# First weights in four pieces, another order at the first stage's end, and rearranged merge and norm steps

### What is the reference?

```python
h = rmsnorm(x, norm_mix_pre)
proj = h @ w_in                      # RWKV-7 | short conv | attention | gates
y_a = rwkv7_time_mix(p_rwkv, ...)    # recurrence over the tokens
y_b = short_conv_mix(p_conv, conv_w)
y_c = dilated_attention_mix(p_attn)
g_a, g_b, g_c = split(sigmoid(p_gate), 3)
merged = (g_a * (y_a @ wb[:512]) + g_b * (y_b @ wb[512:1024]) + g_c * (y_c @ wb[1024:]))
x = x + rmsnorm(merged @ w_out, norm_mix_post)
h = rmsnorm(x, norm_ffn_pre)
gate, up = split(h @ w_ffn_in, 2)
x = x + rmsnorm((silu(gate) * up) @ w_ffn_out, norm_ffn_post)
```

### Which lines change?

The first slot is fetched in four pieces of 256 KB, each behind the chunk of the input that it multiplies, and the first two tiles alternate chunk by chunk. The last short product of the projection (`ws 13`) stands before the last sum of squared keys, and the share of filling before the recurrence grows from 5.0 to 7.6. The last branch's product is laid out in two column halves, each over all four row tiles; its gated sum, the transposes and the output product follow half by half. The norms multiply by the gain before the root is known and by the root afterwards, together with the residual sum. ScalarE's function tables for root and SiLU are loaded by small instructions ahead of their use.

```diff
--- before.py
+++ after.py
@@ -79,8 +79,8 @@
 N_CONSTS = 640 + SEQ
 
 
-FIRST_ORDER = [(0, (0, 1)), (1, (0, 1)), (0, (2, 3)), (1, (2, 3)), (0, (4, 5, 6, 7)), (1, (4, 5, 6, 7))]
-FIRST_SUM, LAST_SUM = 12, 14
+FIRST_ORDER = [(m, (2 * i, 2 * i + 1)) for i in range(4) for m in range(2)]
+FIRST_SUM, LAST_SUM = 13, 14
 
 
 def make_plan():
@@ -105,7 +105,7 @@
     slots += near_values + [("pv_far", 0), ("pv_far", 1), ("pv_near",)]
     slots += gate(2) + branch(2) + gate(1) + gate(0) + branch(1)
 
-    slots += branch(0) + [("m_turn",)] + [("out", i) for i in range(4)]
+    slots += branch(0) + [("m_turn", 0), ("out", 0), ("m_turn", 1)] + [("out", i) for i in range(1, 4)]
     up = lambda m: [("up", m, i) for i in range(4 if UP_WIDTH[m] == 256 else 2)]
     slots += up(0)
     for m in range(1, UPS):
@@ -157,7 +157,7 @@
                 for i in range(KEYS // P):
                     add(None, u, "turn", spec[1], i, cost=213)
             elif kind == "m_turn":
-                for a in range(4):
+                for a in (2 * spec[1], 2 * spec[1] + 1):
                     add(None, None, "m_turn", a, cost=213)
             elif kind == "f_turn":
                 for a in range(UP_WIDTH[spec[1]] // P):
@@ -215,6 +215,11 @@
             products(u, n, kind, range(4 * spec[2], 4 * spec[2] + 4), 0, width=TAIL if kind == "tail" else OWN)
         elif kind == "pair":
             products(new_unit("own", spec[1]), n, "own", range(KT), 0, tiles=2, pitch=256)
+        elif spec[0:2] == ("branch", 0):
+            i = spec[2]
+            u = new_unit(*spec[0:2 + i])
+            for k in range(4):
+                add(n, u, "wide", kind, k, k * 512, 256, i * 256, 256, k == 3, cost=430)
         elif kind in ("gate", "branch"):
             u = new_unit(kind, spec[1]) if spec[2] == 0 else units.index((kind, spec[1]))
             for i in range(2):
@@ -428,6 +433,7 @@
 
         consts_loaded, params_loaded, ups_loaded = sem("consts_loaded"), sem("params_loaded"), sem("ups_loaded")
         x_loaded = [sem(f"x_loaded_{i}") for i in range(4)]
+        first_loaded = [sem(f"first_loaded_{i}") for i in range(4)]
         raw_loaded = [sem(f"raw_loaded_{i}") for i in range(RAWS + BESIDE + len(xn_raws) + len(att_raws) + NT + 3 + len(own_raws))]
         products_done, unit_read, sums_read = sem("products_done"), sem("unit_read"), sem("sums_read")
         dve_chain, act_chain = sem("dve_chain"), sem("act_chain")
@@ -469,7 +475,7 @@
         POINTS = ["v", "toks", "mt", "x", "l1", "l2", "l3", "l4", "cross", "w", "x0", "u0", "s0", "x1", "u1", "s1"]
         GAP = {"v": 1.33, "toks": 0.0, "mt": 3.42, "x": 1.66, "l1": 2.19, "l2": 2.19, "l3": 2.19, "l4": 1.05, "cross": 1.05, "w": 0.0,
                "x0": 1.09, "u0": 1.2, "s0": 1.07, "x1": 0.9, "u1": 1.2, "s1": 1.07}
-        FILLS = [((0, "start"), 5.0)]
+        FILLS = [((0, "start"), 7.6)]
         FILLS += [((T, point), GAP[point]) for T in range(NT) for point in POINTS]
         FILLS += [((NT, "y"), 3.0), ((NT, "ystd"), 5.6)]
         whole = sum(gap for _, gap in FILLS)
@@ -514,7 +520,7 @@
             raw_prev.append(held[i])
             raw_after.append(max([free[i]] + raw_after[-1:]))
             held[i], free[i] = n, slot_end[n]
-        raw_turn = [16 * raw_of[:n + 1].count(raw_of[n]) for n in range(N_SLOTS)]
+        raw_turn = [16 * raw_of[1:n + 1].count(raw_of[n]) for n in range(N_SLOTS)]
 
         def slot_mark(n):
             return marks[slot_end[n]]
@@ -617,7 +623,8 @@
                 sp.dma_start(x_win[:, 2 * i:2 * i + 2], x_window[:, 2 * i:2 * i + 2]).then_inc(x_loaded[i], 16)
                 if i == 0:
                     sp.dma_start(params[:, 0:C_OMMU], params_in).then_inc(params_loaded, 16)
-                    load(0)
+                c = slice(512 * i, 512 * i + 512)
+                sp.dma_start(raws[raw_of[0]][:, c], weights[0][:, c]).then_inc(first_loaded[i], 16)
             load(1)
             sp.dma_start(consts[:], consts_in).then_inc(consts_loaded, 16)
             sp.dma_start(lora_up[:], lora_up_in).then_inc(ups_loaded, 16)
@@ -905,11 +912,16 @@
 
             stream(unit_end[OUT])
 
+            def load_table(function):
+
+                s.activation(small[:, 44:45], eps, function)
+
             def root(i):
 
                 act.wait_ge(z_summed, i + 1)
                 s.activation(rstd(i), ps[:, 0, i:i + 1], ACT.Sqrt, bias=eps, scale=1.0 / D).then_inc(z_root, 1)
 
+            load_table(ACT.Sqrt)
             act.wait_ge(products_done, marks[unit_end[OUT]])
             s.activation(squares, ps[:, bank(OUT)], ACT.Square, accum_out=small[:, 40:41]).then_inc(squared_z, 1)
             root(0)
@@ -918,7 +930,9 @@
                 last = s.activation(squares[:, quarter[q]], z[:, quarter[q]], ACT.Square, accum_out=small[:, 41 + q:42 + q])
             last.then_inc(squared_z, 1)
             root(1)
+            load_table(ACT.Silu)
             stream(len(steps) + 9)
+            load_table(ACT.Sqrt)
             act.wait_ge(products_done, slot_mark(N_SLOTS - 1))
             s.activation(squares, ps[:, 4], ACT.Square, accum_out=small[:, 43:44]).then_inc(squared_z, 1)
             root(2)
@@ -1077,15 +1091,10 @@
                     dve.wait_ge(sums_read, i + 1)
                     link(v.tensor_tensor(merged[:], merged[:], term[:], ALU.add))
                 else:
-                    for q in range(2):
-                        c = quarter[q]
-                        last = v.tensor_tensor(term[:, c], src[:, c], gate[:, c], ALU.mult)
-                        if q == 1:
-                            last.then_inc(sums_read, 1)
-                            dve.wait_ge(sums_read, i + 1)
-                        else:
-                            link(last)
-                        v.tensor_tensor(merged[:, c], merged[:, c], term[:, c], ALU.add).then_inc(merged_made, 1)
+                    c = quarter[i - 2]
+                    v.tensor_tensor(term[:, c], src[:, c], gate[:, c], ALU.mult).then_inc(sums_read, 1)
+                    dve.wait_ge(sums_read, i + 1)
+                    v.tensor_tensor(merged[:, c], merged[:, c], term[:, c], ALU.add).then_inc(merged_made, 1)
 
             def gate_up(u):
                 m = units[u][1]
@@ -1241,14 +1250,16 @@
                 dve.wait_ge(rstd_made, i + 1)
 
             stream(first_of_slot[S_FFN])
-            invert(0)
             dve.wait_ge(late_loaded, 32)
+            dve.wait_ge(squared_z, 1)
             for q in range(2):
                 c = quarter[q]
-                v.scalar_tensor_tensor(out=z[:, c], in0=ps[:, bank(OUT), c], scalar=rstd(0), in1=gains[:, 0, c], op0=ALU.mult,
-                                       op1=ALU.mult).then_inc(z_read, 1)
-                dve.wait_ge(z_read, q + 1)
-                v.tensor_tensor(z[:, c], z[:, c], x_own[:, c], ALU.add).then_inc(x_added, 1)
+                v.tensor_tensor(z[:, c], ps[:, bank(OUT), c], gains[:, 0, c], ALU.mult).then_inc(z_read, 1)
+            invert(0)
+            dve.wait_ge(z_read, 2)
+            for q in range(2):
+                c = quarter[q]
+                v.scalar_tensor_tensor(out=z[:, c], in0=z[:, c], scalar=rstd(0), in1=x_own[:, c], op0=ALU.mult, op1=ALU.add).then_inc(x_added, 1)
             pre = par(C_FPRE, KT).rearrange("p (c a) -> p a c", c=2)
             for q in range(2):
                 dve.wait_ge(h_turned, q + 1)
@@ -1256,11 +1267,14 @@
                                 pre[:, 2 * q:2 * q + 2].unsqueeze(3).broadcast_to((P, 2, 2, OWN)), ALU.mult).then_inc(h_kept, 1)
             invert(1)
             stream(len(steps) + 9)
+            dve.wait_ge(squared_z, 3)
+            for q in range(2):
+                last = v.tensor_tensor(f_silu[:, q], ps[:, 4, quarter[q]], gains[:, 1, quarter[q]], ALU.mult)
+            link(last)
             invert(2)
             for q in range(2):
                 c = quarter[q]
-                link(v.scalar_tensor_tensor(out=f_tok[:, q], in0=ps[:, 4, c], scalar=rstd(2), in1=gains[:, 1, c], op0=ALU.mult, op1=ALU.mult))
-                v.tensor_tensor(z[:, c], f_tok[:, q], z[:, c], ALU.add).then_inc(out_made, 1)
+                v.scalar_tensor_tensor(out=z[:, c], in0=f_silu[:, q], scalar=rstd(2), in1=z[:, c], op0=ALU.mult, op1=ALU.add).then_inc(out_made, 1)
 
 
         @block.tensor
@@ -1270,7 +1284,9 @@
 
             def emit(p):
                 kind, n, u, args, _ = steps[p]
-                if n is not None and first_of_slot[n] == p:
+                if n == 0 and args[1] % 2 == 0:
+                    pe.wait_ge(first_loaded[args[1] // 2], 16)
+                if n is not None and n > 0 and first_of_slot[n] == p:
                     pe.wait_ge(raw_loaded[raw_of[n]], raw_turn[n])
                     if kind == "tile":
                         what, k = args[0:2]
@@ -1447,6 +1463,8 @@
                     turn_rstd()
                     loras(0)
                     loras(1)
+                if j == NJ - 1:
+                    stream(A_END)
```

(3 more changed lines are left out.)

### Where does the old version spend its time?

One profiled execution on the slowest core, in us unless ns is written; L12 is line 12 of the kernel. 1 busy time (PEld: TensorE's weight loads), 2 busy tenths in 40 slices (PEclk: granted clock), 3 DMA queues, 4 the chain that ended last, 5 costly groups with the idle time before them and its releaser, 6 DMA issues.

```text
span 383.3 us, 8852 instructions; the slowest of 8 cores (371.2 to 383.3 us)
## 1 busy us (share of the span) xinstructions
PE 332.4 (87%) x3647; PEld 191.3 (50%) x3647; DVE 145.0 (38%) x334; ACT 117.6 (31%) x245; POOL 3.7 (1%) x11
## 2 busy tenths in 40 slices
PE   0998899999989979988999885898987789999962
PEld 0443434344778867977888563544322233333320
DVE  1517373434446623764046751465062020000001
ACT  2312766574730243112362041111331212000002
POOL 1000000000010000000000000000000000000000
PEclk9999888888888888888799997999998969999998
DMA  7999630303269144038578639999999999999980
GB/s 187 320 341 351 236 112 0 109 0 106 62 230 302 57 156 168 3 137 271 178 212 239 184 108 294 333 344 336 340 339 337 345 352 319 345 343 333 347 325 27
DMA packets 13159, 87.45 MB, mean 228 GB/s; under 512 B 1600, under 2 KB 1856, under 8 KB 3136
## 3 DMA queue, kind: packets, MB, share of 16 engines
q1 hardware_dynamic: 12672, 85.31, 67.2%
q0 software_dynamic: 448, 1.57, 1.3%
HBM read 86.62 MB, written 0.26 MB: 227 GB/s over the span
## 4 chain that ended last, share of the span: by engine, by line
PE 61%; DVE 11%; DMA 10%; issue 6%; ACT 6%; SPq 3%; DVEq 0%; ACTq 0%
PE ps L1305 20%; PE ps L1323 11%; DMA w_raw<-weights 10%; PE ps L1316 4%; SPq L614 3%; PE ps L1521 3%; PE ps L1361 2%; PE ps L1498 2%; PE ps L1352 2%; PE ps L1377 2%; DVE tt L1173 1%; PE ps L1488 1%; PE ps L1553 1%; PE ps L1546 1%; PE ps L1328 1%
## 5 line engine op out<-in xcount | busy, mean ns | idle before, releaser
L1305 PE MATMUL ps<-xn,w_raw 128*128 128x512 f32 x112 | 59.2, 692 | 1.8 <-DVE xn L965 1.8
L1305 PEld LDWEIGHTS ps<-xn,w_raw 128*128 128x128 f32 x112 | 24.2, 219 | 35.9 <-issue 35.9
L1305 PE MATMUL ps<-xg,w_raw 128*128 128x512 f32 x32 | 17.3, 696 | 10.0 <-DMA w_raw<-weights 10.0
L1096 DVE SCALAR_TENSOR_TENSOR f_tok<-ps,small,f_silu 128x256 f32<-128x256 f32 (+1 forms) x6 | 2.8, 462 | 55.1 <-ACT f_silu L787 55.1
L1316 PE MATMUL ps<-xs_own,w_raw 128*64 128x68 f32 (+1 forms) x576 | 23.6, 248 | 0.0
L1316 PEld LDWEIGHTS ps<-xs_own,w_raw 128*64 128x64 f32 x576 | 21.7, 159 | 1.2 <-issue 0.6
L1173 DVE TENSOR_TENSOR tt<-tt,ps 64x128 f32<-64x128 f32 (+1 forms) x48 | 13.8, 287 | 14.5 <-PE ps L1521 14.0
L1323 PE MATMUL ps<-w_raw,h_t 128*64 128x512 f32 x72 | 17.9, 634 | 0.2 <-DVE h_t L1255 0.2
L1305 PEld LDWEIGHTS ps<-xg,w_raw 128*128 128x128 f32 x32 | 7.1, 225 | 19.1 <-issue 19.1
L1193 DVE TENSOR_TENSOR state<-state,ps 128x256 f32<-128x256 f32 x7 | 2.9, 421 | 33.7 <-PE ps L1553 33.7
L1135 DVE TENSOR_TENSOR mt<-ps,consts 128x256 f32<-128x256 f32 x16 | 6.2, 421 | 23.8 <-PE ps L1501 12.0
(11 more groups left out here) (264 smaller groups left out, 532.1 us busy)
## 6 DMA issues: line engine op xcount, KB each, us to landing
w_raw<-weights SPq DMA_DIRECT2D x43, 1024.0 KB, 17.4
w_raw_rwkv<-weights SPq DMA_DIRECT2D x12, 1024.0 KB, 17.0
w_raw_xn<-weights SPq DMA_DIRECT2D x6, 1024.0 KB, 18.8
w_raw_att<-weights SPq DMA_DIRECT2D x5, 1024.0 KB, 20.6
w_raw_mix<-weights SPq DMA_DIRECT2D x4, 1024.0 KB, 11.6
x_win<-x_window SPq DMA_DIRECT2D x4, 512.0 KB, 10.9
w_raw<-x_tok SPq DMA_DIRECT2D x2, 1024.0 KB, 10.7
w_raw_score<-weights SPq DMA_DIRECT2D x2, 1024.0 KB, 20.6
```

The lines of the kernel that those rows point to most:

```text
L1305: ins = t_.matmul(ps[:, bank(u), 0:many], w[:, c:c + P], given, start=(k == 0), stop=(k == KT - 1))
```

### How fast was the old version?

| | |
|---|---|
| median of 3 runs | 381.33 us (379.37 to 385.28) |
| the profiled execution's own time | 384.84 us |
| its span, slowest core (7) | 383.3 us |
| spans of the 8 cores | 371.2 to 383.3 us |
| PE busy | 332.4 us, 87% |
| DVE busy | 145.0 us, 38% |
| ACT busy | 117.6 us, 31% |
| HBM read, mean over the span | 86.62 MB, 227 GB/s with what is written |
| chain that ended last, by engine | PE 61%, DVE 11%, DMA 10%, issue 6%, ACT 6%, SPq 3% |

### Did it help?

The edit saved 0.88% of the run time.

In a longer series of 20 executions each, the medians are 382.69 us with the change and 384.79 us for the kernel before. Both hold executions in which cores of one die had a lower granted clock, so the time is read from the comparison that leaves those out: a ratio of 0.9912, 95% interval 0.9884 to 0.9940. That is 3.4 us of 381.33 us (2.3 to 4.4). Repeated later beside new executions of the kernel before, the changed kernel gave 0.9893 (0.9851 to 0.9935).

The account below looks back on a forecast made before the run. Bounds in turn: TensorE waiting for first weights, then busy to about 235 us, full DMA engines to 372 us, a serial tail. Start 3.4 + filling 0.6 + tail 2.1 = 6.1 us, giving 375.2 us, range 371.0 to 379.2.

Parts of the forecast that it names:

- the tail: After the last product: table load of 1.28 us behind earlier work, two VectorE steps beside sum and root; 2.1 us together.
- the DMA stretch: From 235 to 372 us: DMA engines full at 336 to 344 GB/s, length dependent on bytes, last weights deciding the last products.
- the early start: Kernel start: first quarter of the weights lands near 6.5 us, first matmul moves from 10.04 to 6.6 us, 3.4 us gained.
- the filling: Before the recurrence: longer filling removes 1.32 us of TensorE idle time at 109 us, leaving less for later gaps; 0.6 us.
- The early start carries to the full DMA stretch: From the first stage to the full DMA stretch: TensorE-bound work passes on the 3.4 us won at the first matmul.
- the forecast's way to no gain: Small early transfers delay one another, recurrence starts 1.4 us later behind the longer filling, only the tail stays: about 380 us.
- Nothing for the branch halves, the merge and the first norm: Between 288 and 310 us: some 3 us saved on TensorE's path, counted as nothing because the DMA engines are already full.

### Why was the prediction partly right: the tail and the DMA stretch held, the early start was half as large, the filling gave nothing?

The forecast was 375.2 us, 6.1 us faster; the kernel became 3.4 us faster (ratio 0.9912, 0.9884 to 0.9940). The direction is right and the sum too large: 6.1 us lies outside the measured 2.3 to 4.4 us. By that ratio 381.33 us become 378.0 us, inside the forecast range of 371.0 to 379.2 us; the median of the long series, 382.69 us, lies above it. Two terms of the sum failed: the early start, counted at 3.4 us and measured at 1.7, and the longer filling, counted at 0.6 us and worth nothing. The main cause of the gain is two pieces: the start, about 1.7 us, and the last norm, 2.1 us. With these two parts of the change alone the ratio was 0.9849 (0.9773 to 0.9925), so the rest of the change isn't needed for the gain.

- **The last norm, forecast at 2.1 us.** This held. From the end of the last product to the end of the kernel it was 7.20 to 7.29 us on the eight cores and is 5.09 to 5.19 us: the 1.28 us of table load now run beside the last products, and two of four VectorE steps stand ahead of the root. The Trainium skill, in "ScalarE: Activation LUTs", section "What ACT_TABLE_LOAD costs", gives about 1283 ns for such a load; this trace agrees, with 1.28 us.
- **The first matmul 3.4 us earlier, at 6.6 us.** This is the step that failed in size. With the first weights fetched in four pieces the first matmul starts at 7.55 to 11.33 us, as a mean of the cores 1.64 us earlier (10.58 to 8.94), and the first product on the normalised input 1.67 us earlier (30.55 to 28.88). The forecast let the first quarter of the weights land near 6.5 us, 4.5 us after its issue at 2.0 us, and had no row for a transfer of that size behind others. Measured from issue, the whole megabyte landed after 7.5 to 9.3 us (mean 8.4) and the quarter after 5.3 to 9.1 us (mean 6.7). Core 7 of the changed kernel shows it (stretch, length, busy PE, PEld, DVE, ACT, POOL, granted clock, DMA share, GB/s):

```profile
2.00:5.00 3.00, 0.00 (x0) 0.00 (x0) 0.01 (x1) 0.26 (x1) 0.29 (x1) 1.00 0.93 224
5.00:7.00 2.00, 0.00 (x0) 0.00 (x0) 1.07 (x7) 1.99 (x3) 0.00 (x0) 1.00 0.86 56
7.00:9.34 2.34, 0.00 (x0) 0.03 (x1) 0.00 (x0) 0.19 (x1) 0.00 (x0) 1.00 0.88 191
```

  Between 5 and 7 us the engines are busy 0.86 of the time and move only 56 GB/s: the transfers are slow, not absent. The piece's packets of 2 KB took 0.52 us there as a mean, where 0.084 us is the median of the kernel. By 9.34 us 0.67 + 0.11 + 0.45 = 1.23 MB have come in (rate times length), while the first chunk, the parameters and the first piece are 0.83 MB: 0.4 MB of what was issued later had overtaken the end of the piece. The Trainium skill says in "DMA: Bandwidth & Descriptors", section "Why a DMA increments its semaphore by 16 and not by 1", that a transfer runs on up to 16 engines that finish independently; the 0.4 MB agree with that, and a transfer then lands with its slowest engine. Issuing the piece ahead of the input did not help: it landed after 5.0 us as a mean, the input behind it after 7.4 instead of 4.1 us, and the first matmul came at 10.28 us as a mean, where it came at 8.77 us in the changed kernel beside it. Why the early transfers are slow was not settled.
- **The early start carries to the full DMA stretch.** This is borne out. From the first product on the normalised input to the recurrence 68.9 to 69.0 us pass in both kernels, on every core with a full clock up to there, so the recurrence starts earlier by as much as the start did, and the longer filling doesn't hold it up, which was part of the forecast's way to no gain. From there to the stretch the granted clock differs by core, 0.90 to 0.97 between 100 and 215 us in the changed kernel, and the stretch begins between 212 and 221 us; the 1.7 us can't be read off there. But with the start 1.4 us later, by the piece issued first, the mean span of the cores with a clock of 0.94 or more was 1.2 us longer.
- **The filling before the recurrence, forecast at 0.6 us.** Wrong, and the 0.6 us were worked out from no row. The idle time ahead of the recurrence did vanish, and it was even larger than read: 2.47 to 2.50 us on the six cores with a full clock up to there, 1.32 us on cores 6 and 7, whose clock was lower (0.82) and one of which the forecast was read from. But it ended with VectorE's `ep_own`, and the recurrence started at the same time with the filling and with it put back to 5.0 (97.3 and 97.4 us). With it put back the changed kernel had the same ratio, 0.9893 and 0.9893, and a mean span 1.3 us shorter (370.0 against 371.3 us); added alone to the kernel before, the longer filling made the mean span 1.6 us longer (377.9 against 376.3 us). So it may even cost more than 1 us; the ratios don't show this, and why it would stays open.
- **Nothing for the branch halves, the merge and the first norm.** This held. Alone, they brought one core into the feed-forward stage 5.1 us earlier, more than the forecast's 3 us, and it then waited 7.8 us for weights where it had waited 2.2 us; the ratio was 0.9990 (0.9845 to 1.0135). The full DMA stretch is as long as before. Core 7 of the kernel before (columns as above):

```profile
227.00:373.00 146.00, 125.43 (x1064) 53.37 (x1059) 35.26 (x89) 24.80 (x57) 1.08 (x2) 0.94 0.99 336
```

  In the changed kernel it took 147 us on core 7, from 221 to 368 us, and on all cores of both kernels 145 to 148 us at 333 to 338 GB/s. "DMA: Bandwidth & Descriptors" of the Trainium skill, section "Where 436 GB/s comes from", gives about 358 GB/s as one core's share of an HBM stack that two cores use; the rates measured here lie 6 to 7% below it.

Start and tail, each read from the timelines, make 1.7 + 2.1 = 3.8 us, inside the measured 2.3 to 4.4 us.

### What carries over to other kernels?

When a stretch is bound by bytes, its length is fixed (here 145 to 148 us for 49 MB): only what lets it begin earlier, or what follows its last byte, changes the end, however much faster the engines get in between. An idle gap is worth something only if the work that moves into it was on the path; look at what ends the gap, and on several cores, since the core that one page shows may have had another clock. A first transfer cut to a quarter does not land in a quarter of the time (here 6.7 instead of 8.4 us): take its time from the landing of a small transfer at that place in the queue, not from bytes over bandwidth.

### What did the runs show of the hardware that was not expected?

In the first microseconds of these kernels the place in the queue counts for more than the size. The 512 KB input chunk landed 4.1 us after issue as the first transfer and 7.4 us as the second (means of eight cores); the 256 KB piece 5.0 us as the first and 6.7 us as the third. The parameters, only 41.5 KB, landed 3.4 to 4.5 us after issue as the second transfer and 6.2 to 9.0 us as the third, on every core just behind the input chunk ahead of them.

The neighbouring cores 0 and 1, 2 and 3, 4 and 5, 6 and 7 don't get their first piece together. In each of the four pairs of the changed kernel the earlier core starts at 7.55 to 8.04 us and the later at 9.09 to 11.33 us. Before, the earlier cores started at 9.75 to 10.13 us and the later at 10.97 to 11.52 us, so the pieces helped the earlier core by 2.2 us (10.00 to 7.80, means) and the later by 1.1 us (11.16 to 10.08). A later profile of the changed kernel shows the same, 7.00 to 7.92 us and 9.52 to 10.53 us; which core of a pair is the earlier one differs.
